# Score units written in pairs into halves of both score banks, and a later wait for the low halves of the weights

## The edit

Score units come in pairs, in the order in which they are scored. The first of a pair takes columns 0 to 255 of both score banks, the second columns 256 to 511; in the new list one product step or two (`g0.6.0`, `mem.0.0`, or `p.7` and `p.6`) stands between the two. TensorE waits for VectorE's read of both units of the last pair before it starts a pair, and not inside a pair. VectorE's `negated` starts when the scores of the whole pair are done. In the weight products TensorE waits for `w_hi` at first, and for `w_lo` only ahead of the third pass. The orders of TensorE, ScalarE, VectorE and GpSimd are new lists; the DMA queue's list is the same.

```diff
-halo_keys@2 g0.4.0 g0.4.1 scores.0 g0.5.0 queries.1.1@1 g0.5.1 g0.6.0 scores.1 g0.6.1 g0.7.0 g0.7.1 queries.1.0@0
-mem.0.0 scores.2 p.0@1 mem.0.1 mem.1.0 mem.1.1 mem.2.0 mem.2.1 mem.3.0 p.1@0 pv.0@1 mem.3.1 scores.3 mem.4.0 mem.4.1
-mem.5.0 pv.1@1 mem.5.1 scores.4 mem.6.0 mem.6.1 mem.7.0 p.2@0 mem.7.1 scores.5 g1.0.0 p.3@1 g1.0.1 g1.1.0 scores.6
-g1.1.1 g1.2.0 pv.3@1 g1.2.1 pv.2@0 g1.3.0 g1.3.1 g1.4.0 scores.7 mem_keys.0@0 g1.4.1 g1.5.0 g1.5.1 g1.6.0 p.5@1 g1.6.1
-p.6@0 g1.7.0 g1.7.1 g2.0 g2.1 p.4@1 g2.2 g2.3 g2.4 g2.5 mem_keys.1@1 g2.6 pv.4@0 pv.6@1 scores.8 g2.7 o0.0.0 pv.5@0
-scores.9 o0.0.1 o1.0.0 o1.0.1 p.7@0 o0.1.0 o0.1.1 scores.10 o1.1.0 o1.1.1 o0.2.0 pv.7@1 o0.2.1 scores.11 o1.2.0 o1.2.1
-p.9@0 o0.3.0 p.8@1 o0.3.1 o1.3.0 o1.3.1 o0.4.0 p.10@1 pv.9@0 o0.4.1 o1.4.0 o1.4.1 p.11@1 o0.5.0 o0.5.1 o1.5.0 o1.5.1
+halo_keys@2 g0.4.0 g0.4.1 g0.5.0 g0.5.1 scores.0 g0.6.0 scores.1 queries.1.0@0 g0.6.1 g0.7.0 g0.7.1 scores.2 mem.0.0
+scores.3 mem.0.1 mem.1.0 mem.1.1 mem.2.0 mem.2.1 mem.3.0 mem.3.1 scores.4 mem.4.0 scores.5 mem.4.1 mem.5.0 p.1@0
+mem.5.1 mem.6.0 mem.6.1 mem.7.0 p.0@0 mem.7.1 g1.0.0 g1.0.1 g1.1.0 g1.1.1 g1.2.0 g1.2.1 g1.3.0 p.2@0 g1.3.1 p.3@1
+g1.4.0 g1.4.1 pv.1@0 g1.5.0 pv.0@1 g1.5.1 g1.6.0 g1.6.1 pv.2@0 pv.3@1 g1.7.0 g1.7.1 g2.0 queries.1.1@0 g2.1 p.5@1
+p.4@0 scores.6 g2.2 scores.7 g2.3 pv.4@0 mem_keys.0@1 g2.4 g2.5 pv.5@1 g2.6 g2.7 o0.0.0 o0.0.1 mem_keys.1@0 o1.0.0
+o1.0.1 o0.1.0 scores.8 p.7@0 p.6@1 scores.9 o0.1.1 o1.1.0 pv.7@0 o1.1.1 scores.10 pv.6@1 scores.11 o0.2.0 o0.2.1
...
         def segment_scores(u, s):
             width, per_bank = 512 // segments(u), segments(u) // 2
-            return sc[s // per_bank][:, s % per_bank * width:(s % per_bank + 1) * width]
+            first = 256 * (SCORED.index(u) % 2) + s % per_bank * width
+            return sc[s // per_bank][:, first:first + width]
...
             def second_queries(k, t):
                 j = Q1 + k // 2
-                wait_lo(pe, j)
+                wait_hi(pe, j)
                 for a, b in PASSES:
+                    if b == 1:
+                        wait_lo(pe, j)
...
             def gates(bank, j, first_col, k):
                 for i in range(2):
                     for a, b in PASSES:
+                        if b == 1:
+                            wait_lo(pe, j)
...
             def scores(u):
-                if SCORED.index(u) > 0:
-                    pe.wait_ge(sc_neg, count(DVE_ORDER, "negated", SCORED[SCORED.index(u) - 1]))
-                else:
+                n = SCORED.index(u)
+                if n > 0 and n % 2 == 0:
+                    for v in SCORED[n - 2:n]:
+                        pe.wait_ge(sc_neg, count(DVE_ORDER, "negated", v))
+                elif n == 0:
                     pe.wait_ge(h_sum, 1)
...
             def negated(u):
-                wait_scored(dve, u)
+                wait_scored(dve, SCORED[SCORED.index(u) | 1])
```

In the first part of TensorE's list the transposes of the keys and the row of norms (`r`) move:

```diff
-q0.6 q0.7 q1.0.0 q1.0.1 q1.1.0 q1.1.1 q1.2.0 keys.1@2 q1.2.1 q1.3.0 keys.0@3 q1.3.1 q1.4.0 q1.4.1 q1.5.0 q1.5.1 r@2
-q1.6.0 q1.6.1 q1.7.0 q1.7.1 queries.0.0@2 g0.0.0 g0.0.1 queries.0.1@3 g0.1.0 g0.1.1 g0.2.0 g0.2.1 g0.3.0 g0.3.1
+q0.6 q0.7 q1.0.0 q1.0.1 q1.1.0 q1.1.1 q1.2.0 q1.2.1 q1.3.0 q1.3.1 keys.0@2 r@3 q1.4.0 q1.4.1 q1.5.0 keys.1@3 q1.5.1
+q1.6.0 q1.6.1 queries.0.1@2 q1.7.0 queries.0.0@3 q1.7.1 g0.0.0 g0.0.1 g0.1.0 g0.1.1 g0.2.0 g0.2.1 g0.3.0 g0.3.1
```

More of the change, by code:

```diff
@@ L75 @@
-o0.6.0 pv.11@0 o0.6.1 o1.6.0 o1.6.1 o0.7.0 o0.7.1 o1.7.0 o1.7.1 end.0 end.1 end.2 end.3 end.4
+q0.6 q0.7 q1.0.0 q1.0.1 q1.1.0 q1.1.1 q1.2.0 q1.2.1 q1.3.0 q1.3.1 keys.0@2 r@3 q1.4.0 q1.4.1 q1.5.0 keys.1@3 q1.5.1
+q1.6.0 q1.6.1 queries.0.1@2 q1.7.0 queries.0.0@3 q1.7.1 g0.0.0 g0.0.1 g0.1.0 g0.1.1 g0.2.0 g0.2.1 g0.3.0 g0.3.1
+halo_keys@2 g0.4.0 g0.4.1 g0.5.0 g0.5.1 scores.0 g0.6.0 scores.1 queries.1.0@0 g0.6.1 g0.7.0 g0.7.1 scores.2 mem.0.0
+scores.3 mem.0.1 mem.1.0 mem.1.1 mem.2.0 mem.2.1 mem.3.0 mem.3.1 scores.4 mem.4.0 scores.5 mem.4.1 mem.5.0 p.1@0
@@ new lines @@
+mem.5.1 mem.6.0 mem.6.1 mem.7.0 p.0@0 mem.7.1 g1.0.0 g1.0.1 g1.1.0 g1.1.1 g1.2.0 g1.2.1 g1.3.0 p.2@0 g1.3.1 p.3@1
+g1.4.0 g1.4.1 pv.1@0 g1.5.0 pv.0@1 g1.5.1 g1.6.0 g1.6.1 pv.2@0 pv.3@1 g1.7.0 g1.7.1 g2.0 queries.1.1@0 g2.1 p.5@1
+p.4@0 scores.6 g2.2 scores.7 g2.3 pv.4@0 mem_keys.0@1 g2.4 g2.5 pv.5@1 g2.6 g2.7 o0.0.0 o0.0.1 mem_keys.1@0 o1.0.0
+o1.0.1 o0.1.0 scores.8 p.7@0 p.6@1 scores.9 o0.1.1 o1.1.0 pv.7@0 o1.1.1 scores.10 pv.6@1 scores.11 o0.2.0 o0.2.1
+o1.2.0 p.9@0 o1.2.1 o0.3.0 o0.3.1 o1.3.0 o1.3.1 o0.4.0 p.8@1 o0.4.1 o1.4.0 p.10@0 o1.4.1 o0.5.0 p.11@1 o0.5.1 pv.9@0
@@ L76 @@
+o1.5.0 o1.5.1 pv.11@1 o0.6.0 o0.6.1 o1.6.0 o1.6.1 o0.7.0 o0.7.1 o1.7.0 o1.7.1 end.0 end.1 end.2 end.3 end.4
 """
 ACT_TEXT = """
[L78 to L86, removed]
@@ L87 @@
-y_half.6 y_half.5 exp.8 tanh.4 w_hi.31 p_hi.7 y_hi.1.0 exp.9 w_hi.32 exp.10 y_half.7 exp.11 w_hi.33 p_hi.9 p_hi.8
-y_hi.1.1 w_hi.34 p_hi.10 y_half.9 w_hi.35 p_hi.11 y_half.11 y_hi.2.1 y_hi.2.0
+x_hi.0 w_hi.0.0 x_hi.1 w_hi.0.1 w_hi.1.0 w_hi.1.1 x_hi.3 x_hi.2 w_hi.2 w_hi.3 x_hi.4 x_hi.5 w_hi.4 w_hi.5 x_hi.6
+x_hi.7 w_hi.6 w_hi.7 w_hi.8 token_squares.0 token_squares.1 squares.1 squares.0 halo_part w_hi.9 token_squares.2
+squares.3 w_hi.10 squares.2 values_hi.0 w_hi.11 mem_hi.0 mem_hi.1 r_diag values_hi.1 w_hi.12 mem_hi.3 mem_hi.2 r_bc
@@ new lines @@
+keys_copy.0 w_hi.13 mem_hi.4 halo_squares keys_copy.1 w_hi.14 mem_hi.6 mem_hi.7 q_copy.0.1 w_hi.15 q_copy.0.0 sinks.0
+sinks.1 token_squares.3 mem_hi.5 squares.4 w_hi.16 sinks.3 even_values token_squares.4 w_hi.17 halo_keys_copy
+halo_values_hi w_hi.18 squares.5 sinks.2 w_hi.19 q_copy.1.0 exp.1 w_hi.20 tanh.0 exp.0 w_hi.21 exp.2 w_hi.22 exp.3
+tanh.1 p_hi.1 w_hi.23 sinks.5 squares.6 p_hi.0 mem_values_hi.0 w_hi.24 exp.5 w_hi.25 sinks.4 squares.7 exp.4 p_hi.2
+mem_values_hi.1 p_hi.3 sinks.7 w_hi.26 sinks.6 y_half.1 y_half.0 w_hi.27 y_half.2 y_half.3 y_hi.0.0 w_hi.28 q_copy.1.1
@@ L89 @@
+tanh.2 y_hi.0.1 p_hi.4 p_hi.5 tanh.3 w_hi.29 mk_copy.0 y_half.4 exp.7 exp.6 y_half.5 w_hi.30 mk_copy.1 tanh.4 w_hi.31
+p_hi.7 p_hi.6 y_hi.1.0 exp.9 y_half.7 w_hi.32 y_half.6 exp.8 p_hi.9 exp.10 y_hi.1.1 exp.11 w_hi.33 w_hi.34 p_hi.8
+p_hi.10 w_hi.35 p_hi.11 y_half.9 y_half.11 y_hi.2.0 y_hi.2.1
 """
 DVE_TEXT = """
-x_lo.0 w_lo.0.0 x_lo.1 w_lo.0.1 w_lo.1.0 w_lo.1.1 x_lo.2 x_lo.3 w_lo.2 w_lo.3 x_lo.5 x_lo.4 w_lo.4 w_lo.5 x_lo.6
-x_lo.7 w_lo.6 w_lo.7 w_lo.8 constants x_var.0 sums.1 sums.0 variance.1 halo_sum variance.0 w_lo.9 values_lo.0
@@ L93 @@
[L93 to L102, removed]
+x_lo.0 w_lo.0.0 x_lo.1 w_lo.0.1 w_lo.1.0 w_lo.1.1 x_lo.3 x_lo.2 w_lo.2 w_lo.3 x_lo.5 x_lo.4 w_lo.4 w_lo.5 x_lo.6
@@ new lines @@
+x_lo.7 w_lo.6 w_lo.7 w_lo.8 constants x_var.0 sums.1 sums.0 variance.1 halo_sum variance.0 w_lo.9 x_var.1 sums.3
+variance.3 w_lo.10 norm.0 w_lo.11 values_lo.0 sums.2 norm.1 w_lo.12 values_lo.1 variance.2 mem_lo.0 norm.3 w_lo.13
+norm.2 mem_lo.1 mem_lo.2 w_lo.14 mem_lo.3 mem_lo.4 mem_lo.7 w_lo.15 halo_var mem_lo.6 mem_lo.5 sums.4 halo_norm
+w_lo.16 variance.4 x_var.2 w_lo.17 halo_values_lo norm.4 w_lo.18 negated.1 w_lo.19 z.0 z.1 negated.0 w_lo.20 negated.2
+negated.3 w_lo.21 recip.1 recip.0 recip.2 w_lo.22 sums.5 recip.3 variance.5 gate.0 gate.1 p_lo.1 negated.5 w_lo.23
@@ new lines @@
+negated.4 sums.6 w_lo.24 variance.6 mem_values_lo.0 p_lo.0 norm.5 norm.6 w_lo.25 sums.7 p_lo.2 variance.7 recip.4
+p_lo.3 recip.5 w_lo.26 y_sum.1 y_sum.0 w_lo.27 mem_values_lo.1 y_sum.2 y_sum.3 z.2 norm.7 y_lo.0.0 z.3 w_lo.28
+y_lo.0.1 p_lo.4 p_lo.5 negated.7 negated.6 w_lo.29 y_sum.4 recip.7 z.4 gate.2 recip.6 y_sum.5 w_lo.30 gate.3 w_lo.31
+p_lo.7 negated.9 p_lo.6 y_lo.1.0 negated.8 recip.9 y_sum.7 w_lo.32 y_sum.6 negated.10 negated.11 recip.8 p_lo.9 gate.4
+y_lo.1.1 recip.10 recip.11 w_lo.33 w_lo.34 p_lo.8 p_lo.10 w_lo.35 p_lo.11 y_sum.9 y_sum.11 y_lo.2.0 y_lo.2.1
@@ L103 @@
 """
 POOL_TEXT = """
-minus_dist x_power.0 power.1 power.0 power.2 power.3 x_power.1 halo_power power.5 x_power.2 power.4 normalise.0
-normalise.1 normalise.2 product.0.0 normalise.3 power.6 power.7 product.0.1 normalise.5 normalise.6 normalise.4
-normalise.7 product.1.0 normalise.9 normalise.8 normalise.10 product.1.1 normalise.11 product.2.1 product.2.0
+minus_dist x_power.0 power.1 power.0 x_power.1 power.3 power.2 halo_power power.4 x_power.2 normalise.1 normalise.0
+normalise.2 normalise.3 power.5 power.6 power.7 normalise.4 normalise.5 product.0.0 product.0.1 normalise.7
@@ L108 @@
+normalise.6 product.1.0 normalise.9 product.1.1 normalise.8 normalise.10 normalise.11 product.2.0 product.2.1
 """
@@ L974, in first_queries @@
                 wait_hi(pe, j, k % 2)
-                wait_lo(pe, j, k % 2)
                 for a, b in PASSES:
+                    if b == 1:
+                        wait_lo(pe, j, k % 2)
                     for t in range(TILES):
@@ L1047, in output @@
                 for a, b in PASSES:
+                    if b == 1:
+                        wait_lo(pe, OUT + k)
                     last = pe.matmul(bank, ys[:, k, a, t * P:(t + 1) * P], weights(OUT + k, b, cols),
```

(2 more changed lines are left out.)

## What the kernel has to compute

```python
def reference(x, mem, ...):
    mk, mv = jnp.split(rms_norm(mem, mem_norm_g) @ mem_w_kv, 2, axis=-1)
    mk = rms_norm(mk.reshape(B, -1, MEM_HEADS, HEAD_DIM), mem_k_norm_g)
    u = rms_norm(x, norm_g[i]) @ w_in[kind][j]
    u_mix, u_memq, u_gate = jnp.split(u, [MIXER_IN[kind], MIXER_IN[kind] + MEM_WIDTH], axis=-1)
    y_mix = sliding_window_sink_attention(u_mix, ...)     # 16 heads of 64, 2 kv heads, chunks of 64, window 128
    y_mem = memory_cross_attention(u_memq, ..., mk, mv)   # 4 heads, 256 memory tokens
    y = jnp.concatenate([y_mix, y_mem], axis=-1) * jax.nn.silu(u_gate)
    x = x + y @ w_out[i]
```

## The kernel as it stood

| | |
|---|---|
| time, median of 2 | 142.74 us (142.68 to 142.8) |
| time of the profiled execution | 142.68 us |
| its span, slowest of 8 cores | 140.9 us (the cores: 139.5 to 140.9) |
| granted TensorE clock, mean of the core | 1.00 |
| busy: TensorE matmul, VectorE, ScalarE, GpSimd | 133.5, 111.1, 99.8, 41.4 us |
| DMA | 25.08 MB, mean 178 GB/s |

### Its profile

How to read it: one execution, slowest core, us unless ns; L and a number is a source line. 1 busy time by engine, 2 the same in 40 slices (tenths; PEclk the granted TensorE clock), 3 DMA queues, 4 the chain that set the end, 5 groups by cost and what they waited for, 6 DMA issues and landing times.

```text
span 140.9 us, 2489 instructions; the slowest of 8 cores (139.5 to 140.9 us)
## 1 busy us (share of the span) xinstructions
PE 133.5 (95%) x790; PEld 111.6 (79%) x790; DVE 111.1 (79%) x253; ACT 99.8 (71%) x218; POOL 41.4 (29%) x57
## 2 busy tenths in 40 slices
PE   7969899999998999999999999989999999999992
PEld 7945688888686999988777999979777768888881
DVE  0356986648999998999999999999899888852253
ACT  5347866666999999989678998777569778441200
POOL 3000000038407437122009512944003298002100
PEclk9999999999999999999999999999999999999999
DMA  4899999999999998387344440445444000000034
GB/s 122 168 278 308 337 319 350 293 248 343 352 246 322 329 328 312 97 249 183 126 149 149 158 149 0 149 149 154 149 149 151 0 5 0 0 2 2 0 121 177
DMA packets 8733, 25.08 MB, mean 178 GB/s; under 512 B 1232, under 2 KB 2000, under 8 KB 8720
## 3 DMA queue, kind: packets, MB, share of 16 engines
q1 hardware_dynamic: 8720, 24.93, 56.5%
HBM read 23.87 MB, written 1.05 MB: 177 GB/s over the span
## 4 chain that ended last, share of the span: by engine, by line
PE 56%; DMA 18%; DVE 8%; ACT 6%; POOL 4%; issue 4%; SPq 2%; ACTq 0%; DVEq 0%; POOLq 0%
PE acc L1048 19%; DMA raw<-in_w 18%; PE acc L1016 14%; PE acc L1008 8%; PE turn L1119 4%; PE sc L1104 3%; ACT w_split L546 2%; DVE w_split L725 2%; POOL p_score L507 2%; PE turn L1183 2%; PE turn L989 2%; PE sc L1114 2%; DVE p_score L875 2%; POOL y L515 2%; PE turn L1192 1%
## 5 line engine op out<-in xcount | busy, mean ns | idle before, releaser
L725 DVE TENSOR_TENSOR w_split<-raw,w_split 128x1024 fp32r<-128x1024 f32 (+1 forms) x35 | 41.5, 1193 | 7.3 <-ACT w_split L546 4.4
L546 ACT ACTIVATE w_split<-raw 128x1024 fp32r<-128x1024 f32 x31 | 32.6, 1057 | 9.3 <-PE acc L1016 3.6
L1016 PE MATMUL acc<-xn,w_split 128*128 128x256 f32 x240 | 32.7, 288 | 0.0
L1016 PEld LDWEIGHTS acc<-xn,w_split 128*128 128x128 f32 x240 | 29.9, 191 | 1.0 <-issue 0.3
L1048 PE MATMUL acc<-w_split,y_split 128*128 128x512 f32 (+1 forms) x120 | 29.3, 391 | 0.0
L1048 PEld LDWEIGHTS acc<-w_split,y_split 128*128 128x128 f32 x120 | 21.5, 188 | 5.0 <-issue 1.0
L507 POOL TENSOR_TENSOR p_score<-p_score,rinv 128x512 f32<-128x512 f32 x12 | 16.1, 1359 | 21.0 <-DVE rinv L882 20.9
L677 ACT ACTIVATE p_score<-p_score,nmax 128x129 f32<-128x129 f32 (+1 forms) x40 | 16.5, 417 | 0.8 <-DVE nmax L875 0.8
L497 POOL TENSOR_TENSOR ur<-uvar,half 128x8 f32<-128x8 f32 (+1 forms) x8 | 13.0, 1636 | 11.8 <-DVE uvar L781 6.7
L515 POOL TENSOR_TENSOR y<-y,gate 128x512 f32<-128x512 f32 (+1 forms) x6 | 7.6, 1270 | 22.8 <-DVE y L903 22.8
L1008 PE MATMUL acc<-w_split,y_split 128*128 128x512 f32 x48 | 12.6, 402 | 0.0
(11 more groups left out here) (110 smaller groups left out, 194.7 us busy)
## 6 DMA issues: line engine op xcount, KB each, us to landing
raw<-in_w SPq DMA_DIRECT2D x31, 512.0 KB, 7.4
raw<-in_w SPq DMA_DIRECT2D x4, 256.0 KB, 5.6
x_tok<-in_x SPq DMA_DIRECT2D x2, 512.0 KB, 16.5
y<-in_memT SPq DMA_DIRECT2D x4, 256.0 KB, 14.9
gate<-in_mem SPq DMA_DIRECT2D x2, 512.0 KB, 10.4
gate<-in_xT SPq DMA_DIRECT2D x3, 320.0 KB, 10.0
out<-x_tok SPq DMA_DIRECT2D x3, 256.0 KB, 2.2
y<-in_w SPq DMA_DIRECT2D x1, 512.0 KB, 11.6
```

The source lines that it names most:

```text
L546: act.activation(ws[:, j % W_RING, 0, :], unit_place(j), ACT.Copy).then_inc(w_hi, 1)
L725: dve.tensor_tensor(ws[:, j % W_RING, 1, cols], unit_place(j)[:, cols], ws[:, j % W_RING, 0, cols].bitcast(F32), ALU.subtract).then_inc(w_ ...
L1016: last = pe.matmul(bank[:, i * TOK:(i + 1) * TOK], weights(j, b, slice(first_col + i * P, first_col + (i + 1) * P)), x_part(k, a, slice(0, ...
```

## Forecast, written ahead of the run

The prediction took TensorE to bound the kernel and counted a net gain of about 0.6 us from the new order alone: 142.74 - 0.6 = 142.1 us, 8 times in 10 between 140.7 and 143.5 us.

## Measured

Run time went up by 5.1%.

The changed kernel takes 150.33 us (median), the kernel before took 142.79 us beside it. The ratio is 1.0511, with a 95% interval from 1.047 to 1.0551: slower by about 5%, where 142.1 us was forecast. The cores' spans in the profiled execution (150.16 us) are 146.6 to 148.4 us; before they were 139.5 to 140.9 us.

A forecast was written before the change was run, and what follows sets the result against it.

The forecast's parts named there:

- The later waits for the low halves buy nothing: TensorE's weight products: no steady-part wait is on the low half of a weight unit, so loosening it gains nothing.
- The halves of the banks buy nothing, because TensorE never waited for the reading of the scores: Score banks: none of TensorE's waits is on VectorE's reading of them, so the wait removed cost nothing.
- No switch is saved, since other work stands between the two units: TensorE scoring: a true burst would save six switches, about 1.2 us; the new list keeps twelve, so nothing is counted.
- The new lists bring one or two small waits, and the old three go: TensorE's waits for norm row (0.5 us), normalised keys (0.3), GpSimd's scores (0.6): all gone gives 1.4 us; small new waits expected.
- The way to the other side: Scores reach softmax in pairs; probability transposes wait 0.6 us at five pairs, 3 us, ending at 145.7; slower by over 2%: 0.05.

## Looking back

### Why the prediction was wrong

The main cause of the slowdown is that TensorE now waits for VectorE's reads of the scores, above all one wait of 2.7 us and the fall of TensorE's clock behind it. In the changed kernel TensorE may not score a pair before VectorE has read both units of the pair ahead, because both halves of both score banks are then in use. VectorE's list puts a weight split and two gate products between its reads of units 1 and 0. TensorE stood still for 2.7 us on six of the eight cores and 3.0 and 3.1 us on the other two, and then worked at a granted clock of mostly 0.50, 1.2 GHz, which cost another 1.7 us on seven cores and 3.4 us on the eighth. With VectorE's two reads side by side there, and side by side also for the pair of units 8 and 9, where TensorE had waited 1.2 us, the kernel took 145.1 us against 142.5 us of the kernel before; the changed kernel took 150.33 us against 142.79 us. By the median span over all cores that takes away 4.5 of 7.0 us. With only the pair of units 2 and 3 scored four product steps later (and the pair behind it one step), so that the 2.7 us wait and the fall behind it went, it was 3.5 of the 7.0 us.

Point by point:

- **The later waits for the low halves buy nothing.** Right. No wait of the kernel before in its steady part was on a low half. With these waits alone the kernel took 142.94 us against 143.02 us. The fear that more semaphore waits inside the product steps would cost time was unfounded.
- **The halves of the banks buy nothing, because TensorE never waited for the reading of the scores.** Right as far as it goes, and this is where the argument stopped too early. That a wait is absent from the profile before says that loosening it gains nothing. It doesn't say that the new rule is harmless. Here the rule was made stricter at the border of each pair: two reads instead of one, and a read may start only when both units are scored. With this rule in the old order the kernel took 163.31 us. There TensorE never waited for the reads; VectorE stood idle for 3.7 us ahead of its first read, where it had been 0.4 us, and TensorE waited later for what VectorE and GpSimd had not done yet.
- **No switch is saved, since other work stands between the two units.** Borne out by the rows: the changed kernel still enters scoring twelve times, and each entry at the full clock takes about 0.65 us from its start to the start of the next work.
- **The new lists bring one or two small waits, and the old three go.** This step failed. It left out how much work the new lists put between the units of a pair on VectorE, and how much on TensorE. The GpSimd wait of 0.6 us did go, and the norm row's fell from 0.5 to 0.3 us. The wait for normalised keys went from 0.3 to 0.7 us on the slowest cores (up to 0.5 us before, 0 to 1.3 us after, by core), and in came 2.7, 1.2, 0.5, 0.2 and 0.2 us. Summed over all lines, the wait time of a core rose from 3.3 to 8.0 us in the middle. The two lists laid side by side would have shown it from durations of before: between scoring unit 1 and unit 2 TensorE's new list has four transposes and three gate steps, 0.44 + 3 x 0.72 = 2.6 us. VectorE has two reads of 1.33 us, a split of 1.2 us and two gate products of 0.6 us, together 5.1 us. A wait of 2.5 us was there to be read, and 2.7 us came. The forecast counted VectorE as behind TensorE, where it costs nothing. Over the whole span VectorE has idle time, but in the kernel before it was busy for 14.8 of the 15 us from 60 to 75 us and again from 75 to 90 us, and the chain of waits that ended last ran through VectorE from 78.2 to 87.4 us.
- **The clock.** The forecast priced a stall at its own length. The granted clock was 1.00 in every slice of the profile before, so nothing in it showed the second cost. With the same wait filled by 13 matmuls whose result nobody reads, the clock stayed at 1.00 on all eight profiled cores and the median span of the cores fell from 147.05 to 145.5 us, though the next score unit started at the same moment (65.18 and 65.11 us). The time of the kernel, which the slowest core sets, was 149.9 us, no clear gain. The Trainium skill, page "TensorE: Matmul & The Clock Gate", section "What's actually happening", says that the clock gate has two levels, half rate when idle and full rate when busy. The trace agrees on the levels: slices wholly inside the low stretch read 0.50, those outside 1.00. The half rate came behind the standstill, though, while TensorE was full of work.
- **The way to the other side.** The forecast named waits of 0.6 us on GpSimd's normalised scores at five pairs, 145.7 us, and gave slower by over 2% a chance of 0.05. The direction and the thought (scores in lumps, served by a full VectorE) were right, the place was not: the waits sat on the freeing of the banks, and one of them was more than four times as long.

What stays open: with the reads side by side 2.45 us by the median span of the cores are left over the kernel before. TensorE's waits, summed per core, are then 4.85 us in the middle against 3.3 us before, on 0.5 us for a `pv` and 0.7 us for the last probabilities, the keys (0 to 1.7 us by core), 0.4 us still for the reads of a pair, and 0.2 us for memory queries. The difference of the two sums is 1.5 us of it; about 0.9 us is not in any listed wait, and no run isolates it. The early stretch, where the lists of keys and norm row were also new, was not undone alone.

Why both reads must be awaited although the halves are disjoint was not tried on the chip. The Trainium skill, page "PSUM — Partial Sum Buffer", section "PSUM bank collisions raise a hardware error", says that a TensorE write and a VectorE read of one bank in the same partitions must not overlap, even in different columns. No run here shows it. By that rule the halves can never work as a double buffer, and a pair is one larger buffer that fills and empties as a whole. In the kernel before a unit did not fill the score banks: it took columns 0 to 255 of both, and columns 256 to 511 lay unused. So a pair takes twice the columns, and the two banks still change hands as a whole.

### What to carry to other kernels

Two halves of a buffer with a wait on both are not a double buffer: the writer waits for the last reader of the group, so the readers' place in their own engine's list becomes part of the critical path. Before trusting a new order, sum both engines' lists between the two semaphores: here 2.6 us on the writer against 5.1 us on the reader gave the stall without any run. And price a stall on TensorE with the clock behind it: 2.7 us of standing still cost 1.7 us more on six of the eight cores.

### What the runs showed of the hardware

The granted clock need not fall while TensorE stands still. On core 6 of the changed kernel it read 1.00 all through the standstill (62.4 to 65.1 us) and 0.68, 0.50, 0.50 and 0.61 in the four slices of 1 us behind it, in which TensorE was busy for 0.89 us or more. So the slices of the wait itself can look innocent, and the loss must be looked for behind it.

The length of a wait alone does not say what the clock takes. On core 4, where TensorE stood still from 60.2 to 63.3 us, the clock read 0.88 in the slice from 62 to 63 us, 0.50 in the six behind it and 0.71 in the next, 3.4 us lost; on core 5 a wait of 3.0 us went with 1.7 us lost, as much as the 2.7 us waits of the six others. With VectorE's reads side by side, a wait of 1.44 us on one core had a fall behind it. With the pair rule in the old order, a wait of 2.5 us on core 5 (from 99.9 to 102.4 us) had none. And in 8 of the 88 spans of single cores of the changed kernel the mean clock was 1.000; no trace of those is kept, so whether their wait was as long is not known.
